# Forms, down-projection adds and first mixer slabs in another order on VectorE and ScalarE

## The edit

One form's temporary, B11's, moves from a spare place of the staging buffer to the buffers `gbuf` and `hid`. The forms' last steps and the first adds of the down projection are interleaved on VectorE. The weight sums for the first two seven-product tiles move from output groups 0 and 4 to groups 3 and 5. The load into the first staging place waits for form T4 and not for B22. On TensorE the chunk of two tiles begins three output groups, and not two, before its last tile is needed. In the last chunk the splits of the first mixer slabs are placed between the adds.

```diff
--- before.py
+++ after.py
@@ -404,7 +404,12 @@
         def form_lo(n):
             return form(n, h_lo, t_lo)
 
-        FORM_SPARE = {FORM_T1: 0, FORM_T3: 1, FORM_T2: 0, FORM_B21: 1, FORM_T4: 0, FORM_B11: 1, FORM_B22: 0}
+        row_temp = squares2[:, :, :].rearrange("p a (h t) -> p (a h) t", h=2)
+
+        def form_temp(n):
+            if n == FORM_B11:
+                return row_temp
+            return spare({FORM_T1: 0, FORM_T3: 1, FORM_T2: 0, FORM_B21: 1, FORM_T4: 0, FORM_B22: 1}[n])
 
         block = ctx.enter_context(nc.Block())
 
@@ -427,7 +432,10 @@
 
                     sp.wait_ge(granule_split, sum(LOADS[d - 2]))
                 if LOADS[d][1] == STAGE:
-                    if d in (D_TILE[PLAIN], D_TILE[PLAIN] + 1):
+                    if d == D_TILE[PLAIN]:
+
+                        sp.wait_ge(form_ready, FORM_T4 + 1)
+                    elif d == D_TILE[PLAIN] + 1:
 
                         sp.wait_ge(form_ready, FORM_B22 + 1)
                     sp.dma_start(flat(staged(d, 1, 1)), w_slabs[d][:, 0:GRANULE]).then_inc(load_landed[d % 2], 16)
@@ -616,6 +624,9 @@
                 pe.wait_ge(t5_made, n + 1)
                 product(part_bank(b + 3), g + 6, FORM_B22, True, True)
 
+            def early(n):
+                return 3 if n == 2 else 2
+
             def down_part(c, j, first_f, end_f):
                 n, b, g = CHUNKS[c], B_DOWN[c] + 2 * j, G_DOWN[c] + j
                 if first_f == 0:
@@ -624,7 +635,7 @@
                 for f in range(first_f, end_f):
                     pe.wait_ge(f_ready, FIRST_TILE[c] + f + 1)
                     first, end = both_parts(b, g, f, (f_hi[:, f], f_lo[:, f]), f == 0, f == n - 1)
-                    if f == (n - 1 if j == 1 else 0):
+                    if f == (n - 1 if 1 <= j < early(n) else 0):
                         first.then_inc(granule_used, 1)
                 if end_f == n:
                     end.then_inc(down_ready, 1)
@@ -635,11 +646,11 @@
                         plain_tile(i)
                     else:
                         seven_products(i)
-                down_part(c, 0, 0, n - 1)
-                down_part(c, 1, 0, n - 1)
-                down_part(c, 0, n - 1, n)
-                down_part(c, 1, n - 1, n)
-                for j in range(2, KT):
+                for j in range(early(n)):
+                    down_part(c, j, 0, n - 1)
+                for j in range(early(n)):
+                    down_part(c, j, n - 1, n)
+                for j in range(early(n), KT):
                     down_part(c, j, 0, n)
 
             def value_slab(g, j, banks):
@@ -1071,7 +1082,7 @@
             a.activation(parts(rstd[:, :]), pair(B_TILE[0] + 4), ACT.Sqrt, bias=eps[:, :]).then_inc(rooted, 1)
 
             def round_form(n):
-                a.activation(form_hi(n), spare(FORM_SPARE[n]), ACT.Copy).then_inc(form_rounded, 1)
+                a.activation(form_hi(n), form_temp(n), ACT.Copy).then_inc(form_rounded, 1)
 
             def round_hidden1(i):
                 act.wait_ge(hid_made, i + 1)
@@ -1133,6 +1144,7 @@
                     if c == len(CHUNKS) - 1:
                         act.wait_ge(down_added, KT * c + j + 1)
                         square(1, j)
+                        split_until((j + 1) // 2 + 1)
 
 
             at_slab(S_V[2][1])
@@ -1386,7 +1398,7 @@
 
             def rest_of_form(n):
                 dve.wait_ge(form_rounded, n + 1)
-                v.tensor_tensor(form_lo(n), spare(FORM_SPARE[n]), form_hi(n).bitcast(F32), ALU.subtract).then_inc(form_ready, 1)
+                v.tensor_tensor(form_lo(n), form_temp(n), form_hi(n).bitcast(F32), ALU.subtract).then_inc(form_ready, 1)
 
             def second_half_forms(k0):
 
@@ -1434,14 +1446,10 @@
                 v.tensor_tensor(f_lo[:, i], hid, f_hi[:, i].bitcast(F32), ALU.subtract).then_inc(f_ready, 1)
 
 
+            dve.wait_ge(f_ready, PLAIN)
+            normalise(row_temp, 0, 4, first_part)
             rest_of_form(FORM_B21)
             rest_of_form(FORM_T4)
-            dve.wait_ge(form_ready, FORM_B21 + 1)
-            normalise(spare(1), 0, 4, first_part)
-            dve.wait_ge(form_ready, FORM_T4 + 1)
-            normalise(spare(0), 4, 4, second_part)
-            rest_of_form(FORM_B11)
-            rest_of_form(FORM_B22)
 
             def first_sums(i):
                 d = D_TILE[i]
@@ -1526,22 +1534,31 @@
                         if following:
                             first_sums(last + 1)
                         rest_of_hidden1(last, n - 1)
-                    if following and j == 0:
+                    if following and j == (0 if c else 3):
                         if not c:
                             first_sums(last + 1)
                         second_sum(last + 1)
                         third_sum(last + 1)
-                    if following and j == 4:
+                    if following and j == (4 if c else 5):
                         first_sums(last + 2)
                         second_sum(last + 2)
                         third_sum(last + 2)
-                    split_to(G_DOWN[c] + j + RING)
+                    split_to(G_DOWN[c] + (j + RING if c or j >= 3 else KT))
+                    if c == 0 and j % 4 == 0:
+                        dve.wait_ge(normed, 20 + j)
                     dve.wait_ge(down_ready, KT * c + j + 1)
                     v.scalar_tensor_tensor(parts(x_t[:, j]), pair(B_DOWN[c] + 2 * j), 0.5, parts(x_t[:, j]), ALU.mult,
                                            ALU.add).then_inc(down_added, 1)
-                    if c == len(CHUNKS) - 1:
+                    if c == 0 and j == 0:
+                        dve.wait_ge(form_ready, FORM_B21 + 1)
+                        normalise(spare(1), 4, 4, second_part)
+                        rest_of_form(FORM_B11)
+                    if c == 0 and j == 1:
+                        rest_of_form(FORM_B22)
+                    if not following:
                         dve.wait_ge(down_added, KT * c + j + 1)
                         prep(1, j, V_MIX)
+                        split_until((j + 1) // 2 + 1)
 
             at_slab(S_V[2][1])
             dve.wait_ge(rooted, 4)
```

## The computation

```python
def rmsnorm(x, g):
    xf = x.astype(jnp.float32)
    y = xf * lax.rsqrt(jnp.mean(xf * xf, axis=-1, keepdims=True) + EPS)
    return (y * g.astype(jnp.float32)).astype(x.dtype)

def swiglu_ffn(h, w_gate, w_up, w_down):
    return (jax.nn.silu(h @ w_gate) * (h @ w_up)) @ w_down
...
    for l in range(DEPTH):
        x = x + 0.5 * swiglu_ffn(rmsnorm(x, ffn1_norm[l]), ffn1_w_gate[l], ffn1_w_up[l], ffn1_w_down[l])

        h = rmsnorm(x, mix_norm[l])
        proj = h @ w_in[l]
        u_conv, q, k, v, g_conv, g_attn = jnp.split(proj, split_at, axis=-1)
...
        x = x + mixed @ w_o[l]

        x = x + 0.5 * swiglu_ffn(rmsnorm(x, ffn2_norm[l]), ffn2_w_gate[l], ffn2_w_up[l], ffn2_w_down[l])
    return rmsnorm(x, final_norm)
```

## Where the time went without the edit

| what | value |
|---|---|
| time, median of 2 runs | 932.77 us (927.67 to 937.88) |
| time of the profiled execution | 929.25 us |
| its span, slowest core (core 6) | 927.5 us |
| spans of the 8 cores | 905.9 to 927.5 us |
| mean granted TensorE clock of core 6 | 0.942 |
| TensorE (PE) busy | 873.0 us, 94% |
| VectorE (DVE) busy | 667.7 us, 72% |
| ScalarE (ACT) busy | 397.2 us, 43% |
| GpSimd (POOL) busy | 55.1 us, 6% |
| chain that ended last | PE 69%, DVE 12%, DMA 10%, ACT 4%, issue 3% |

### One profiled run, no edit

One profiled execution on the slowest core, in us unless ns is written; L12 is line 12 of the kernel. 1 busy time (PEld: TensorE's weight loads), 2 busy tenths in 40 slices (PEclk: granted clock), 3 DMA queues, 4 the chain that ended last, 5 costly groups with the idle time before them and its releaser, 6 DMA issues.

```text
span 927.5 us, 12351 instructions; the slowest of 8 cores (905.9 to 927.5 us)
## 1 busy us (share of the span) xinstructions
PE 873.0 (94%) x4924; PEld 814.4 (88%) x4924; DVE 667.7 (72%) x959; ACT 397.2 (43%) x490; POOL 55.1 (6%) x43
## 2 busy tenths in 40 slices
PE   3999599999999999999999799999999998899996
PEld 2999598999999999999999779988997887876665
DVE  3889646876757656765766646967999876877776
ACT  5434222343224313331342234464224587676665
POOL 3300000000000000000001502100000003000000
PEclk9989689989998899889998889999999999989999
DMA  8220313122112311131123034456232356889994
GB/s 237 81 92 1 91 46 123 60 91 91 47 46 92 117 61 51 46 137 47 46 92 136 1 136 165 159 205 228 92 136 92 136 182 220 296 284 307 313 317 168
DMA packets 20937, 122.06 MB, mean 132 GB/s; under 512 B 2448, under 2 KB 2704, under 8 KB 9104
## 3 DMA queue, kind: packets, MB, share of 16 engines
q1 hardware_dynamic: 19872, 118.80, 37.1%
q10 hardware_dynamic: 864, 1.95, 0.7%
q0 software_dynamic: 144, 0.52, 0.2%
HBM read 120.74 MB, written 0.52 MB: 131 GB/s over the span
## 4 chain that ended last, share of the span: by engine, by line
PE 69%; DVE 12%; DMA 10%; ACT 4%; issue 3%; POOL 1%; SPq 0%; DVEq 0%; ACTq 0%
PE ps L597 9%; PE ps L596 9%; PE ps L593 9%; DMA raw<-w_slabs 9%; PE ps L515 7%; PE ps L517 7%; PE ps L516 7%; PE ps L545 6%; PE ps L547 6%; PE ps L549 6%; DVE w_lo L1352 4%; ACT w_hi L1047 2%; DMA x_t<-x_in 2%; DVE raw L1384 1%; POOL y L495 1%
## 5 line engine op out<-in xcount | busy, mean ns | idle before, releaser
L1352 DVE TENSOR_TENSOR w_lo<-raw,w_hi 128x1024 fp32r<-128x1024 f32 x154 | 186.8, 1238 | 60.2 <-ACT w_hi L1047 59.7
L1047 ACT ACTIVATE w_hi<-raw 128x1024 fp32r<-128x1024 f32 x154 | 158.1, 1055 | 131.1 <-PE ps L515 85.4
L1033 ACT ACTIVATE w_hi<-raw 128x1024 fp32r<-128x1024 f32 (+1 forms) x109 | 100.7, 928 | 184.8 <-PE ps L593 79.6
L1343 DVE TENSOR_TENSOR w_lo<-raw,w_hi 128x1024 fp32r<-128x1024 f32 (+1 forms) x109 | 117.0, 1078 | 50.6 <-ACT w_hi L1033 49.8
L545 PE MATMUL ps<-f_hi,w_hi 128*128 128x352 f32 x352 | 117.3, 334 | 12.8 <-DVE x_t L1540 10.6
L547 PE MATMUL ps<-f_lo,w_hi 128*128 128x352 f32 x352 | 117.1, 333 | 0.0
L593 PE MATMUL ps<-h_hi,w_hi 128*128 128x352 f32 x288 | 96.2, 334 | 0.0
L596 PE MATMUL ps<-h_lo,w_hi 128*128 128x352 f32 x288 | 96.2, 334 | 0.0
L597 PE MATMUL ps<-h_hi,w_lo 128*128 128x352 f32 x288 | 96.2, 334 | 0.0
L549 PE MATMUL ps<-f_hi,w_lo 128*128 128x352 f32 x352 | 88.1, 333 | 0.0
L545 PEld LDWEIGHTS ps<-f_hi,w_hi 128*128 128x128 f32 x352 | 70.1, 199 | 13.4 <-DVE x_t L1540 11.0
(11 more groups left out here) (199 smaller groups left out, 1683.9 us busy)
## 6 DMA issues: line engine op xcount, KB each, us to landing
raw<-w_slabs SPq DMA_DIRECT2D x92, 1024.0 KB, 6.0
raw<-w_slabs SPq DMA_DIRECT2D x18, 768.0 KB, 5.5
raw<-w_slabs SPq DMA_DIRECT2D x18, 256.0 KB, 3.6
x_t<-x_in ACTq DMA_DIRECT2D x5, 352.0 KB, 14.8
x_t<-x_in SPq DMA_DIRECT2D x3, 352.0 KB, 14.4
raw<-w_slabs SPq DMA_DIRECT2D x2, 512.0 KB, 8.6
dist<-dists SPq DMA_DIRECT2D x1, 640.0 KB, 6.2
gain_row<-final_gain POOLq DMA_DIRECT2D x1, 512.0 KB, 5.4
```

Source lines behind the costliest of these rows:

```text
L1047: a.activation(ring_slab(w_hi, s), raw_slab(s), ACT.Copy).then_inc(slab_rounded, 1)
L1343: v.tensor_tensor(ringed(w_lo, first, n, wide), staged(d, at, n, wide), ringed(w_hi, first, n, wide).bitcast(F32), ALU.subtract).then_inc( ...
L1352: v.tensor_tensor(ring_slab(w_lo, s), raw_slab(s), ring_slab(w_hi, s).bitcast(F32), ALU.subtract).then_inc(slab_split, 1)
```

## Measured

The kernel now needs 1.8% less time.

The changed kernel took 917.92 us (median of 11 runs, 914.41 to 921.04). The kernel before took 936.66 us in the same comparison (10 runs, 927.61 to 940.56). The ratio is 0.9821, 95% interval 0.977 to 0.9873: 1.8% faster. Both sides of a 2% gain lie inside the interval. Every ratio with an interval in this document compares only executions in a like state of the granted clock, so it is not the quotient of the two medians.

The account below looks back on a forecast made before the run. TensorE was taken to set the pace, waiting on VectorE's order. Terms 10.6 + 2.2 + 5.3 + 5 = 23 us, less 2 us and another 1 to 2 us, left about 20 us: 912 us predicted, range 904 to 922 us.

Parts of the forecast that it names:

- the 10.6 us: First down projection: TensorE's whole 10.6 us wait for the add goes, VectorE reaching it some 3 us early.
- the 5.3 us ahead of the mixer: Last chunk: splitting the first mixer slabs between the adds removes the 5.3 us wait before the first mixer product.
- the half clock: After both long waits: without them, each stretch of some 5 us at half clock shrinks by about 2.5 us.
- the two-tile chunk: Two-tile chunk: starting the third group early covers the 2.2 us wait on f_lo.
- VectorE late at the first seven-product tile: First seven-product tile: 2 us taken off because VectorE's second pair of sums comes close to it.
- its strongest way to no gain: First seven-product tile: delayed sums and splits make TensorE stand about as long before it; kernel stays near 932 us.
- a lower clock elsewhere: Elsewhere in the kernel: a TensorE that rests less is granted a slightly lower clock, taking off another 1 to 2 us.

## Afterwards

### Why the time fell by 1.8%, and where the forecast was off

**The main cause.** TensorE stood still because VectorE had put work that could wait ahead of adds that TensorE waited for. In the first down projection the add for output group 0 stood behind a weight load that hadn't landed and the sums of those weights: 10.6 us of idle time on the slowest core of the first profile, 9.5 to 14.9 us on other cores and chips. With nothing but those sums (and the splits that depend on them) moved to later output groups, the kernel ran at 0.9876 (interval 0.9839 to 0.9912) of the kernel before, and the wait fell to 3.0 us on the slowest core. With those sums put back ahead of the first add, and all the rest of the change kept, 3.5 to 5.5 us of it came back. With the mixer's first slabs alone split between the adds of the last down projection, it ran at 0.991 (0.9879 to 0.994) and the 5.3 us wait was gone. With both, the third output group started early in the two-tile chunk, the forms interleaved and the load freed earlier, the stretch from TensorE's first down product to the first query product was 24.8 us shorter in executions that stayed off the 0.81 clock, in which the kernel went from 914.22 and 912.98 us to 888.64 us.

**Right: the 10.6 us.** The prediction said that VectorE would reach the first add some 3 us ahead of TensorE's need, and that the whole wait would go. It is gone in all profiles of the changed kernel. The first add ended at 94.48 us, and TensorE began the fifth output group, the first that needs it, at 101.41 us: 6.9 us ahead (4.1 us on cores at full clock). The prediction put the sums behind the fourth add; they stand behind the third and ahead of the fourth, which is therefore the close one, with 1.5 us to spare at full clock (106.58 against 108.09 us on the slowest core of the 888.64 us execution).

**Right: the 5.3 us ahead of the mixer.** They went in full, and TensorE did not wait for the adds, although VectorE's passes between them became longer.

**Right: the half clock.** After each of the two long waits TensorE worked at 0.50 (1.2 of 2.4 GHz) for about 5 us, some 2.5 us lost each time. In the changed kernel this is gone behind both. The Trainium skill says the same of an idle TensorE: "TensorE: Matmul & The Clock Gate", "What's actually happening", has its clock halved when it has not been busy of late. With TensorE made idle again for 12.7 us in the changed kernel, it worked at half clock for 2.9 to 6.0 us behind that and lost 1.5 to 2.9 us, so the trace agrees.

**Too large: the two-tile chunk.** The prediction had 2.2 us of wait for the last tile's `f_lo` covered by starting a third output group early. The trace shows 1.2 us left, so the term was worth 1.0 us of idle. On most cores half clock had followed that wait too (3.4 us at half speed, some 1.6 us lost), which the prediction did not count; it is gone as well. Without the 0.81 level, the stretch from the last add of the first down projection to the last add of this chunk fell from 48.1 to 45.1 us; up to 1 us of that is only where its first border lies, as it took 46.2 us with TensorE made idle for longer in the first down projection, at the same 1.2 us for `f_lo` and no half clock behind it.

**Not there: VectorE late at the first seven-product tile.** The prediction took off 2 us for it. No wait stands there in the trace. Nor did its strongest way to no gain come, that the delayed sums would make TensorE stand ahead of that tile for as long as it had stood for the add.

**Too small: the 0.81 clock.** The prediction took off 1 to 2 us for a lower clock elsewhere. On the slowest core of the first two profiles, from the first down product to the first query product, TensorE worked at 0.81 for 155 us before and for 203 us after. A 128x352 matmul took 160 ns at full clock and 180 ns there, so 48 us more cost 5.3 us. The account then closes: 16.8 us less idle, 4.9 us less at half clock (10.8 us, each matmul 294 and not 160 ns), 5.3 us more at 0.81, together 16.4 us of the 16.7 us measured. It is made up for this stretch alone: behind and ahead of it the span is 4.1 us longer, with 86 us at 0.81 and not 60 us.

**Open: whether the change causes those 5.3 us.** The prediction's reason for its term, that a TensorE that rests less is granted a lower clock elsewhere, is shown by no run. For it speaks that the mean clock of core 6, half clock left out, was 0.956 in the one profile of the kernel before on that chip, and there 13 executions of the changed kernel gave 0.932 to 0.945 with half clock counted, which is at most some 0.004 more without it. On another chip cores 6 and 7 had a mean of 0.921 over six executions of the kernel before and 0.926 over five of the changed one; with half clock left out, by its share in profiles of the two kernels, that is an estimated 0.934 against 0.928. But the six alone spread from 0.907 to 0.932. Against it speaks that TensorE idle again for 10.6 us in the changed kernel did not shorten its time at 0.81 by more than 7 of 334 us. Three more profiles, two of the kernel before and one of the changed one, had no core at 0.81 at all and can't tell. Where the slowest cores were granted it the gain was 1.8% and, on the other chip, 1.6 to 1.7%; in executions without it, 2.7%.

**The total.** The forecast of 912 us came 5.9 us below the measured median. Of that, 3.9 us are the kernel before, which took 936.66 us in the comparison and 932.77 us in the two runs that the forecast started from. The other 2.0 us are the gain: forecast at 20.8 us, measured at 18.7 us by the difference of the medians. By the ratio it was less, 1.79% of 932.77, 16.7 us. The prediction's own sum (23 us less 2 us and less 1 to 2 us) gives 19 to 20 us and so 913 to 914 us; 912 us is a little beyond it. That the total came this close is in part luck, as the terms missed in both directions: the 2 us for a late VectorE and the uncounted half clock one way, the two-tile wait and the 0.81 clock the other. The prediction held a gain of over 2% more likely than one within 2% (0.56 against 0.41), and the bar of 2% lies inside the measured interval.

### What to carry to other kernels

On an in-order engine, look at what stands ahead of the instruction that another engine waits for: work that waits for a DMA belongs behind every short release that can be given without it. Put the work of the next stage (here its first weight splits) into the idle places of this one's tail, and read from the chain of waits whether it fits. Count the half clock behind a long wait as part of the wait's price, and compare stages at the same granted clock before a percentage is carried from one chip to the next.

### What the runs showed of the hardware

Three levels of the granted clock (full, 0.81 and 0.5) in TensorE's timeline of the kernel before, core 6 (start us, duration): the step from one matmul to the next is 0.16, then 0.18, then 0.29 us for the same 128x352 form.

```profile
96.04 0.32 PE L547 MATMUL ps<-f_lo,w_hi 128*128 128x352 f32 x1
96.20 0.48 PE L549 MATMUL ps<-f_hi,w_lo 128*128 128x352 f32 x2
...
97.54 0.35 PE L545 MATMUL ps<-f_hi,w_hi 128*128 128x352 f32 x1
97.72 0.35 PE L547 MATMUL ps<-f_lo,w_hi 128*128 128x352 f32 x1
...
110.98 0.49 PE L547 MATMUL ps<-f_lo,w_hi 128*128 128x352 f32 x1
111.27 0.49 PE L545 MATMUL ps<-f_hi,w_hi 128*128 128x352 f32 x1
```

The clock falls by 19% at the 0.81 level, and the matmul rate by 11% only (160 to 180 ns): at full clock something else than the clock holds this form. Between the two lower levels its time does follow the clock (294 / 180 = 1.63, and 0.8125 / 0.5 = 1.625). So time of this form at 0.81 must not be priced by the clock ratio.

In these records the cores share the 0.81 stretches in pairs. In one profile of the changed kernel, cores 0 and 1 were at that level for 27 us, 2 and 3 for 46, 4 and 5 for 77, and 6 and 7 for 334 us. The Trainium skill ("TensorE: Matmul & The Clock Gate", "Seeing it yourself") has a peak-current limiter take a whole die to 13/16 of the clock when three of its cores run dense matmuls. The level is the one in these records (0.8125), but here the cores of one die differ, and with all eight cores busy three profiles on one chip and three of four on another have no core at that level; the measurements decide.

With the slab splits between the adds, GpSimd's sums of squares now run in pairs, back to back, and VectorE's scaled subtraction beside them takes 2.27 us, where it takes 0.95 us when it is under way first. GpSimd first, then VectorE, in the changed kernel, core 6:

```profile
502.59 4.20 POOL L481 TENSOR_TENSOR acc<-acc,squares 128x704 f32<-128x704 f32 x2 [2.79 <-ACT squares L1068]
```

```profile
502.34 0.95 DVE L1378 SCALAR_TENSOR_TENSOR h_lo<-x_t,vec,h_hi 128x704 fp32r<-128x704 f32 x1
...
505.27 2.27 DVE L1378 SCALAR_TENSOR_TENSOR h_lo<-x_t,vec,h_hi 128x704 fp32r<-128x704 f32 x1
```

The operation begins at 505.27 us, GpSimd's pair ends at 506.79 us, and the operation ends at 507.54 us, 0.75 us behind it: it stood for most of GpSimd's time. The Trainium skill ("SBUF — State Buffer", "Who interferes with whom") has a VectorE instruction with two SBUF inputs and a GpSimd one that reads SBUF exclude each other, and the trace agrees. Three of the eight such subtractions in the last down projection were hit, one before the change; TensorE did not wait for any of them.
